# A third expert size of 96 slots in a two-layer mixture-of-experts trunk

## The edit

A middle size of 96 slots is added. A middle expert handles its first 64 slots on two column halves, as a small one does, and the other 32 on four column quarters: 32 tokens are stationary in each quarter, and each quarter takes 128 of the 512 columns (256 of the 1024 in down). A middle expert has a unit of its own, as a large one. Layer 0 goes from 8 large and 8 small to 4 large, 4 middle and 8 small; layer 1 from 4 large and 12 small to 4 middle and 12 small, the middle ones at positions 0, 1, 4 and 5 of the round instead of 0, 1, 6 and 7 for the large ones. A middle expert's result goes out in six stores. Slots per expert are computed with three more VectorE operations ahead of the loop.

```diff
-BIGS = (8, 4)
+TIERS = ((4, 8), (0, 4))
+ORDERS = ([0, 1, 8, 9, 4, 5, 10, 11, 2, 3, 12, 13, 6, 7, 14, 15], [0, 1, 4, 5, 2, 3, 6, 7, 8, 9, 10, 11, 12, 13, 14, 15])
...
             big: int
+            wide: int
             ranks: list
 
+            def cap(self, v):
+
+                return SMALL_CAP + 32 * (v < self.wide) + 32 * (v < self.big)
+
             def small(self, q):
 
-                return self.ranks[q] >= self.big
+                return self.ranks[q] >= self.wide
+
+            def middle(self, q):
+
+                return self.big <= self.ranks[q] < self.wide
+
+            def columns(self, q):
+
+                return FE * self.cap(self.ranks[q]) // P
...
-        PLANS = (Plan(BIGS[0], [v for j in range(4) for v in (2 * j, 2 * j + 1, 8 + 2 * j, 9 + 2 * j)]),
-                 Plan(BIGS[1], [0, 1, 4, 5, 6, 7, 2, 3, 8, 9, 10, 11, 12, 13, 14, 15]))
+        PLANS = [Plan(*TIERS[l], ORDERS[l]) for l in range(DEPTH)]
...
                     for k in range(KD):
-                        if plan.small(q):
+                        if plan.small(q) or plan.middle(q):
                             for half in range(2):
                                 o = mm(ps[64 * half:64 * half + 64, m, 0:256], X_[:, k, at:at + SMALL_CAP],
                                        W[:, k, 256 * half:256 * half + 256], start=k == 0, stop=k == KD - 1)
                         else:
                             o = mm(ps[:, m, :], X_[:, k, :], W[:, k, :], start=k == 0, stop=k == KD - 1)
+                    for k in range(KD if plan.middle(q) else 0):
+                        for g in range(4):
+                            o = mm(ps[32 * g:32 * g + 32, m, 256:384], X_[:, k, SMALL_CAP:SMALL_CAP + 32],
+                                   W[:, k, P * g:P * g + P], start=k == 0, stop=k == KD - 1)
...
-                    for b in range(2 if plan.small(q) else 4):
+                    for b in range(plan.columns(q) // P):
                         o = tr(ps[:, 2, P * b:P * b + P], hp[:, P * b:P * b + P], ident)
...
-                    if plan.small(q):
+                    if plan.small(q) or plan.middle(q):
                         for k in range(4):
                             half, b = divmod(k, 2)
                             for out_half in range(2):
                                 o = mm(ps[64 * out_half:64 * out_half + 64, 3, :], hT[:, b, 64 * half:64 * half + 64],
                                        W[:, k, 512 * out_half:512 * out_half + 512], start=k == 0, stop=k == 3)
+                            if plan.middle(q):
+                                for g in range(4):
+                                    o = mm(ps[32 * g:32 * g + 32, 4, 0:256], hT[:, 2, 32 * k:32 * k + 32],
+                                           W[:, k, 256 * g:256 * g + 256], start=k == 0, stop=k == 3)
...
+                        if plan.middle(q):
+                            for g in range(4):
+                                act.dma_start(rows_out[l][a + SMALL_CAP:a + SMALL_CAP + 32, 256 * g:256 * g + 256],
+                                              Yb[32 * g:32 * g + 32, q % 2, 512:768]).then_inc(S(f"stored{q % 2}"), 16)
...
-                link(V.tensor_scalar(load_of, rank, float(plan.big), -1.0 / P, ALU.is_lt, ALU.mult))
-                link(V.scalar_tensor_tensor(load_of, load_of, 1.0 / SMALL_CAP, count, ALU.add, ALU.mult))
+                link(V.tensor_scalar(baseE, rank, float(plan.big), None, ALU.is_lt))
+                link(V.scalar_tensor_tensor(capE, rank, float(plan.wide), baseE, ALU.is_lt, ALU.add))
+                link(V.tensor_scalar(capE, capE, 32.0, float(SMALL_CAP), ALU.mult, ALU.add))
+                link(V.reciprocal(load_of, capE))
+                link(V.scalar_tensor_tensor(load_of, count, -0.5, load_of, ALU.add, ALU.mult))
```

More of the change, by code:

```diff
@@ L518, in first_row @@
             def first_row(self, q):
-                v = self.ranks[q]
-                return P * min(v, self.big) + SMALL_CAP * max(v - self.big, 0)
+                return sum(self.cap(v) for v in range(self.ranks[q]))
             def no_row(self):
-                return P * self.big + SMALL_CAP * (NE - self.big)
+                return sum(self.cap(v) for v in range(NE))
             def stores(self, q):
-                return 16 * sum(2 if self.small(p) else 1 for p in range(q % 2, q + 1, 2))
+                return 16 * sum(2 if self.small(p) else 6 if self.middle(p) else 1 for p in range(q % 2, q + 1, 2))
             def runs(self):
@@ L1409, in silu @@
                 def silu(r, q):
-                    n = 256 if plan.small(q) else FE
+                    n = plan.columns(q)
                     act.wait_ge(S("gate_pe"), r.all * NE + (q + 1))
@@ L1416, in turned_h @@
                 def turned_h(r, q):
-                    n = 2 if plan.small(q) else 4
+                    n = plan.columns(q) // P
                     act.wait_ge(S("hT_pe"), r.all * NE + (q + 1))
@@ L1880, in assign @@
                 i.then_inc(S("order_dve"), 1)
[L1881 to L1884, removed]
+                link(V.tensor_scalar(baseE, rank, float(plan.big), None, ALU.min))
+                link(V.scalar_tensor_tensor(baseE, rank, float(plan.wide), baseE, ALU.min, ALU.add))
+                link(V.scalar_tensor_tensor(baseE, rank, 2.0, baseE, ALU.mult, ALU.add))
+                link(V.tensor_scalar(baseE, baseE, 32.0, None, ALU.mult))
                 link(V.tensor_scalar(pl, heads(ps[:, 3, 0:NE * T], T), 4096.0, None, ALU.add))
@@ L1935, in result @@
                 def result(r, q):
-                    n = 512 if plan.small(q) else D
+                    n = 2 * plan.columns(q)
                     dve.wait_ge(S("dn_pe"), r.all * NE + (q + 1))
```

## What the kernel has to compute

```python
def moe_ffn(h, router_w, router_b, w_gate, w_up, w_down):
    t = h.reshape(-1, shp[-1])
    aff = jax.nn.sigmoid((t @ router_w).astype(jnp.float32))
    sel = (aff + router_b.astype(jnp.float32)).reshape(-1, N_GROUPS, EXPERTS_PER_GROUP)
    group_score = jnp.sum(lax.top_k(sel, TOP_K)[0], axis=-1)
    best = jnp.argmax(group_score, axis=-1)
    ...
    _, idx = lax.top_k(sel, TOP_K)
    ...
    out = jnp.zeros_like(t)
    for e in range(N_EXPERTS):
        he = jax.nn.silu(t @ w_gate[e]) * (t @ w_up[e])
        out = out + gates[:, e:e + 1] * (he @ w_down[e])
    return out.reshape(shp)
```

## Baseline

| what | value |
|---|---|
| profiled execution | 1374.44 us, span 1372.6 us |
| TensorE busy | 1196.2 us (87%), 5812 matmuls |
| weight loads of TensorE | 656.6 us (48%), overlapping |
| VectorE, ScalarE, GpSimd busy | 396.4, 221.3, 132.2 us |
| moved by DMA | 325.45 MB, mean 237 GB/s |
| chain that ended last | TensorE 79%, DMA 10%, VectorE 6% |

### Its profile

The page is one execution under the profiler, slowest core; times in us unless marked ns, Lnnn a source line. Parts: engine busy times, 40 slices in busy tenths (PEclk is TensorE's granted clock), DMA queues, the critical chain, the costliest instruction groups (busy, mean ns, idle before and its releaser), DMA issues.

```text
span 1372.6 us, 14516 instructions
## 1 busy us (share of the span) xinstructions
PE 1196.2 (87%) x5812; PEld 656.6 (48%) x5812; DVE 396.4 (29%) x742; ACT 221.3 (16%) x414; POOL 132.2 (10%) x118
## 2 busy tenths in 40 slices
PE   4899998899999399999999099989999399999772
PEld 1444444676644245454544055646764245545440
DVE  0131114774323712121201531126532501111002
ACT  2120121112312210101010312231121210011000
POOL 0002101630000000000000201112100000000001
PEclk8899998979999599999999599999999599999997
DMA  9321115443543269999997512236256269999994
GB/s 358 152 76 61 63 61 213 186 177 131 197 171 122 93 225 401 427 403 430 400 428 270 179 62 82 102 123 234 104 233 276 105 229 397 429 426 426 428 428 177
DMA packets 34016, 325.45 MB, mean 237 GB/s; under 512 B 5664, under 2 KB 5664, under 8 KB 16288
## 3 DMA queue, kind: packets, MB, share of 16 engines
q1 hardware_dynamic: 23328, 292.03, 52.9%
q0 software_dynamic: 4896, 17.83, 3.6%
q10 hardware_dynamic: 5728, 14.68, 2.8%
HBM read 308.79 MB, written 15.74 MB: 236 GB/s over the span
## 4 chain that ended last, share of the span: by engine, by line
PE 79%; DMA 10%; DVE 6%; ACT 2%; issue 2%; POOL 1%; SPq 0%; ACTq 0%; DVEq 0%; POOLq 0%
PE ps L781 14%; PE ps L1123 13%; PE ps L1120 8%; PE ps L1150 6%; PE ps L1025 6%; PE ps L768 6%; PE ps L1145 4%; DMA arena<-in_w_down 4%; PE ps L714 3%; PE ps L938 2%; DMA ring<-in_w_mod 2%; DMA arena<-in_w_up 2%; PE ps L954 2%; PE ps L1100 2%; PE ps L982 1%
## 5 line engine op out<-in xcount | busy, mean ns | idle before, releaser
L781 PE MATMUL ps<-ring,featT 128*128 128x512 f32 (+1 forms) x480 | 186.9, 550 | 0.0
L781 PEld LDWEIGHTS ps<-ring,featT 128*128 128x128 f32 x480 | 90.8, 190 | 92.3 <-issue 89.9
L1933 DVE TENSOR_TENSOR arena<-arena,ps 128x256 f32<-128x256 f32 (+1 forms) x32 | 16.7, 522 | 284.6 <-PE ps L1123 151.1
L1123 PE MATMUL ps<-ring,arena 128*128 128x512 f32 x192 | 90.1, 627 | 2.4 <-ACT arena L1407 2.4
L1123 PE MATMUL ps<-arena 128*128 128x512 f32 x192 | 84.9, 595 | 2.4 <-ACT arena L1407 2.4
L1150 PE MATMUL ps<-arena 128*128 128x512 f32 x192 | 85.3, 597 | 0.0
L768 PE MATMUL ps<-featT,ring 128*128 128x512 f32 (+1 forms) x192 | 82.6, 589 | 2.3 <-ACT featT L1231 2.3
L1145 PE MATMUL ps<-arena 128*64 128x512 f32 x320 | 74.3, 607 | 10.9 <-DMA arena<-in_w_down 6.6
L1025 PE MATMUL ps<-ring,featT 128*128 128x512 f32 x192 | 82.7, 592 | 0.0
L1120 PE MATMUL ps<-arena 128*64 128x256 f32 x640 | 75.1, 388 | 6.3 <-DMA arena<-in_w_up 3.8
L1120 PE MATMUL ps<-ring,arena 128*64 128x256 f32 x640 | 73.4, 382 | 4.6 <-DMA ring<-in_w_gate 2.3
(11 more groups left out here) (276 smaller groups left out, 1406.4 us busy)
## 6 DMA issues: line engine op xcount, KB each, us to landing
arena<-in_w_down SPq DMA_DIRECT2D x32, 2048.0 KB, 15.0
ring<-in_w_mod SPq DMA_DIRECT2D x21, 2048.0 KB, 7.5
arena<-in_w_gate SPq DMA_DIRECT2D x16, 2048.0 KB
arena<-in_w_up SPq DMA_DIRECT2D x16, 2048.0 KB, 14.6
ring<-in_w_gate SPq DMA_DIRECT2D x16, 2048.0 KB, 12.4
ring<-in_w_up SPq DMA_DIRECT2D x16, 2048.0 KB, 13.3
ring<-in_w_in SPq DMA_DIRECT2D x10, 2048.0 KB, 8.1
ring<-in_w_out SPq DMA_DIRECT2D x4, 2048.0 KB, 8.0
```

Source lines behind the costliest of these rows:

```text
L781: o = mm(bank[:, lo:hi], featT[:, k, P * i:P * i + P], W[:, k, lo:hi], start=k == 0, stop=k == KD - 1)
L1123: o = mm(ps[:, m, :], X_[:, k, :], W[:, k, :], start=k == 0, stop=k == KD - 1)
```

## Timing with the edit

Faster: a run takes 1.5% less time than it did.

The changed kernel takes 1353.07 us (median of four runs, 1351.05 to 1356.52) beside 1374.71 us for the kernel before: a ratio of 0.9852, 95% interval 0.9823 to 0.9881, that is 21.6 us less (16 to 24). The profiled execution took 1351.75 us, 22.7 us less than that of before. Ratios leave disturbed runs out and medians do not, so the two need not agree to the last digit.

The account below looks back on a forecast made before the run. TensorE was taken to bound layer 0 and the weight stream the second half of layer 1; 11.6 us (layer 0) + 5 (layer 1) - 1 (VectorE) = 15.6 us saved, giving 1360 us, range 1351 to 1371.

Parts of the forecast that it names:

- Where the limits lie: Where the change acts, TensorE sets the pace in layer 0, the weight stream in the second half of layer 1.
- The saving of one middle expert: Layer 0 loop: gate, up and down together, with one transpose less, save some 2.9 us per expert that becomes middle.
- The quarter pass of gate and up: 64 matmuls of 128 columns each: 2.0 us by columns, estimated 2.5 us because each is short with its own weight load.
- Down: Middle expert's down projection: 5.8 us against 6.97, with 2.0 us for quarters and 0.2 us for switching between halves and quarters.
- The stream of layer 0 lets the gain through: End of layer 0's loop: weights run dry some 20 us before the loop ends, so 11.6 us should come through.
- Layer 1: Loop of layer 1: first two experts free slots up to about 5 us sooner, the weight stream fills earlier; 5 us gained.
- The extra VectorE work: Ahead of each layer's loop: three more small VectorE operations per layer cost about 1 us in all.
- The feared outcomes: 128-column matmuls costing as much as 256-column ones, about 1377 us; less likely, a second loop round, hundreds of us; slower 0.09.

## Review

### Why the prediction was right, and where its terms were off

The forecast was 1360 us (1351 to 1371), faster; 1353.07 us was measured against 1374.71. The main cause is layer 0, and it is TensorE's work: with four of the eight 128-slot experts made 96-slot ones, that loop took 262.8 us in place of 276.8, and with layer 0 changed alone 263.0 us, while the kernel took 1361.8 us. The second cause is layer 1, 250.3 us in place of 256.3, by a weight stream that fills earlier. The two loops gave 20.1 us, against 16.6 forecast for them; most of the rest is a higher clock ahead of the first loop, which the forecast did not have.

- **Where the limits lie.** The forecast took TensorE as the limit of layer 0 and the weight stream as that of layer 1, and this held. From the end of the first expert's gate and up to the start of the last down, layer 0 took 256.66 us in both profiled executions with its old sizes and 242.20 us in all five with its new sizes (the regrouped down below apart); TensorE waited for no weights in either.
- **The saving of one middle expert: mis-sized.** It was put at 2.9 us and was 14.46 / 4 = 3.6 us, by two errors of opposite sign, which by luck partly cancel. A 96-slot expert runs 64 of its slots on two column halves of TensorE and 32 on four column quarters. The quarter pass of gate and up was put at 2.5 us, for fear that 64 short matmuls with a weight load each cost more than their columns; it took 1.88 us, 29 ns each, half of the 60 ns that a 256-column one takes (32 of them in 1.91 us, in a down with its quarters in one block). So gate and up each save 1.4 us and not 0.8. The Trainium skill ("TensorEngine Tiling (Array Packing)", Instruction Overhead) puts the overhead of a matmul at about 60 cycles and says that one of a single column lasts as long as one of 60. The trace agrees with that as a floor: 128 columns lie above it and pay by the column, 29 against 60 ns.
- **Down: mis-sized the other way.** It was put at 5.8 us with 0.2 us for changes between halves and quarters, and took 6.32. It changes between them eight times. With all halves ahead of all quarters down took 5.49 us: six changes fewer saved 0.83 us, 0.14 us each. In the kernel before, a 64-slot expert's down took 3.43 us behind up on the same halves and 3.58 behind full-width transposes: again 0.15 us for one change of width. The Trainium skill ("TensorEngine Tiling (Array Packing)", Key Properties) says that a change of tiling mode drains TensorE; the trace agrees that a change costs time, 0.14 us here, and no row shows the drain itself.
- **The stream of layer 0 lets the gain through: right, and only just.** The forecast read some 20 us by which the stream ran ahead at the end of the loop; the room was about 17. The change took 14.5 us off TensorE and no weight was waited for; with down regrouped, all halves first, 2.7 us more came off, the chain went through a weight load, and TensorE waited 0.6 us for it.
- **Layer 1: right in cause and near in size.** The forecast was 5 us, from the first two experts giving up their slots up to 5 us sooner. The seventh weight load goes out 34.3 us behind the first in place of 39.1, 4.8 us sooner; the loop is 6.1 us shorter, of which 5.0 lie between that first load and the start of the last down but one. In its first 40 us the stream moved 358 GB/s in place of 310, which is 4.5 us at its full rate. With the first two experts large again and the next two middle it moved 306 GB/s, the loop took 257.8 us, and the whole gain of layer 1 was gone. With the first two middle and the next two large it filled as fast (356 GB/s) but dipped to 387 GB/s later, where the changed kernel moved 428. The forecast did not have this second half: if the next pair is large, the fuller stream runs short on it. What that costs is not shown: the loop took 253.3 us, and 252.9 with no large expert in layer 1 but layer 0 as before.
- **The extra VectorE work: near.** From the last ScalarE table load ahead of the loop to its first gate matmul it is 29.65 us before and 30.39 after in layer 0, 26.11 and 26.72 in layer 1: 1.35 us in all against 1 us forecast.
- **The feared outcomes did not come.** 128-column matmuls cost half of 256-column ones, and each layer's loop ran one round.
- **What the forecast did not have.** Some 3 us of the 22.9 us between the profiled spans lie ahead of the first loop, in work that did not change, at a higher granted clock (1.00 against 0.87 between 45 and 62 us, 1.00 against 0.83 between 435 and 445 us). A repeat of the changed kernel had this too and took 23.7 us less than before; the kernel with the regrouped down has the same instructions there and did not have it. Why is open. This share of the gain is not the mechanism of the forecast.
- **What does not add up.** Layer 1 changed alone gained only 2.5 us by its median (3.4 us in its loop), though its stream filled as in the full change and moved 414 GB/s on average in both. The two parts, measured singly, add up to 15 us by medians, 19 by ratios and 17 by loops, and not to 21.6; the clock ahead of the first loop accounts for some of that, and whether the rest is more than the spread of the runs is open.

### What to carry to other kernels

Price a narrow column tile by its columns, and price each change between tile widths by itself: group all work of one width before the next. Here that took 0.83 us off each down, but nothing that shows off the kernel, as the weight stream had no room left. Where a loop ends on a weight stream, ask what starts it: freeing the first slots 4.8 us sooner made the loop 6.1 us shorter, while two later experts shortened without the first brought nothing. Where an engine sets the pace beside a stream near its limit, read how far the stream runs ahead at the end of the loop: that is all a faster engine can still gain, about 17 us here.

### What had not been expected of the hardware

A change between column halves and column quarters costs about 0.14 us in float32; eight of them are an estimated 1.1 us in a down of 6.3 us. And the granted clock of TensorE over identical work ahead of the first loop differed between executions: 0.85 to 0.90 in six profiled executions and 1.00 in two between 45 and 62 us, where the same 32 matmuls took 15.98 to 16.20 us or 13.97. With a second such stretch that is some 3.7 us, more than half of the gain of layer 1. Stretches that begin and end at full clock gave 242.20 us in five executions, to the hundredth, where whole loops spread from 261.4 to 263.0.
